# A modulation chunk multiplied inside the output projection, and the expert chunk of its place fetched earlier

**Profile.** How to read it: one execution, slowest core, us unless ns; L and a number is a source line. 1 busy time by engine, 2 the same in 40 slices (tenths; PEclk the granted TensorE clock), 3 DMA queues, 4 the chain that set the end, 5 groups by cost and what they waited for, 6 DMA issues and landing times.

```text
span 1647.0 us, 20086 instructions
## 1 busy us (share of the span) xinstructions
PE 1551.7 (94%) x8313; PEld 970.0 (59%) x8313; DVE 538.2 (33%) x905; ACT 484.5 (29%) x906; POOL 340.2 (21%) x188
## 2 busy tenths in 40 slices
PE   7999999999999999798899999999999999988976
PEld 4998888984443443243379988899744433423422
DVE  2844453633121121121168344446411212112103
ACT  3445454432112120120154545534321201201202
POOL 0454445730000000000015535468000000000000
PEclk9999999999999999999999999999999999999998
DMA  8823454389999999999995333635999999999995
GB/s 341 343 103 129 188 205 168 139 347 383 423 426 427 428 427 427 427 427 428 418 385 216 136 130 154 250 120 230 356 396 427 427 426 429 426 426 427 427 428 215
DMA packets 54834, 536.72 MB, mean 326 GB/s; under 512 B 13888, under 2 KB 14296, under 8 KB 21720
## 3 DMA queue, kind: packets, MB, share of 16 engines
q1 hardware_dynamic: 54744, 535.43, 79.2%
HBM read 533.05 MB, written 2.36 MB: 325 GB/s over the span
## 4 chain that ended last, share of the span: by engine, by line
PE 68%; DMA 25%; DVE 3%; POOL 1%; ACT 1%; issue 1%; SPq 0%; DVEq 0%; ACTq 0%
PE psum L1127 20%; PE psum L2025 17%; DMA ring<-in_w_e_down 13%; PE psum L2058 7%; DMA C<-in_w_e_down 5%; PE psum L1394 4%; DMA C<-in_w_e_gu 4%; DMA ring<-in_w_ada 4%; PE psum L1323 3%; PE psum L1985 3%; PE psum L823 3%; PE psum L1081 2%; DVE X L2253 1%; POOL WSR L1026 1%; PE psum L817 1%
## 5 line engine op out<-in xcount | busy, mean ns | idle before, releaser
L1127 PE MATMUL psum<-HTH,WSR 128*128 128x384 f32 x1408 | 379.8, 342 | 0.0
L2025 PE MATMUL psum<-ring,arena 128*64 128x512 f32 x1536 | 345.6, 596 | 26.8 <-DMA ring<-in_w_e_gu 23.8
L1026 POOL TENSOR_TENSOR WSR<-ring,WSR 128x1024 fp32r<-128x1024 f32 x88 | 210.7, 2394 | 284.7 <-ACT WSR L1413 284.7
L1127 PEld LDWEIGHTS psum<-HTH,WSR 128*128 128x128 f32 x1408 | 256.6, 188 | 13.7 <-issue 12.1
L2025 PEld LDWEIGHTS psum<-ring,arena 128*64 128x64 f32 x1536 | 112.3, 137 | 226.7 <-issue 190.6
L1127 PE MATMUL psum<-HTL,WSR 128*128 128x384 f32 x704 | 237.5, 337 | 0.0
L2058 PE MATMUL psum<-ring,arena 128*64 128x512 f32 x800 | 181.2, 596 | 20.1 <-DMA ring<-in_w_e_down 15.5
L1413 ACT ACTIVATE WSR<-ring 128x1024 fp32r<-128x1024 f32 x88 | 93.4, 1061 | 282.9 <-PE psum L1127 276.9
L2058 PEld LDWEIGHTS psum<-ring,arena 128*64 128x64 f32 x800 | 64.5, 137 | 116.3 <-issue 116.3
L1127 PEld LDWEIGHTS psum<-HTL,WSR 128*128 128x128 f32 x704 | 132.3, 188 | 0.2
L2025 PE MATMUL psum<-arena 128*64 128x512 f32 x456 | 116.2, 596 | 11.8 <-DMA C<-in_w_e_gu 5.2
(11 more groups left out here) (239 smaller groups left out, 1896.3 us busy)
## 6 DMA issues: line engine op xcount, KB each, us to landing
ring<-in_w_e_gu SPq DMA_DIRECT2D x88, 2048.0 KB, 30.1
ring<-in_w_e_down SPq DMA_DIRECT2D x48, 2048.0 KB, 33.2
ring<-in_w_ada SPq DMA_DIRECT2D x24, 2048.0 KB, 13.0
ring<-in_w_in SPq DMA_DIRECT2D x22, 2048.0 KB, 8.7
arena<-in_w_e_gu SPq DMA_DIRECT2D x18, 2048.0 KB, 31.3
arena<-in_w_e_gu SPq DMA_DIRECT2D x12, 1536.0 KB, 29.0
ring<-in_w_e_gu SPq DMA_DIRECT2D x16, 1024.0 KB, 7.7
arena<-in_w_e_down SPq DMA_DIRECT2D x8, 1536.0 KB, 24.7
```

The source lines that it names most:

```text
L1026: nc.gpsimd.tensor_tensor(WSR[:, 1, i % 2], part_src(i), WSR[:, 0, i % 2].bitcast(F32), ALU.subtract).then_inc(S["w_rest"], 1)
L1127: ins = nc.tensor.matmul(ps[:, 0:TOK], WSR[:, w, i % 2, k, :], x[:, k, :], start=(k == 0 and w == 0 and x is HTH), stop=(k == KT - 1 and w ...
L2025: ins = nc.tensor.matmul(pb[half][64 * m:64 * m + 64, :], XE[:, k, j, :], w[:, half * CH:(half + 1) * CH], start=(k == 0), stop=(k == KT - 1))
```

**Old kernel.**

| | before |
|---|---|
| median of 3 runs | 1645.3 us (1643.83 to 1646.61) |
| the profiled execution | 1648.81 us, its span 1647.0 us |
| TensorE matmul busy | 1551.7 us, 94% |
| VectorE, ScalarE, GpSimd busy | 33%, 29%, 21% |
| bytes moved | 536.72 MB, mean 326 GB/s |
| chain that ended last | PE 68%, DMA 25%, DVE 3% |

**Task.**

```python
def ada_modulation(cond, w_ada, b_ada):
    m = jax.nn.silu(cond) @ w_ada + b_ada
    return jnp.split(m[..., None, :], 6, axis=-1)

# per layer and per group of tokens
sh1, sc1, g1, sh2, sc2, g2 = ada_modulation(c, w_ada[l], b_ada[l])
mix, _ = token_mixers(rms_norm(x, norm1_g[l]) * (1 + sc1) + sh1, *mix_w, ...)   # ends in merged @ w_out
x = x + g1 * mix
x = x + g2 * expert_choice_ffn(rms_norm(x, norm2_g[l]) * (1 + sc2) + sh2, *ffn_w)

def expert_choice_ffn(h, w_router, w_gate, w_up, w_down):
    cap = EC_CAPACITY * L // N_EXPERTS
    aff = jax.nn.softmax((h @ w_router), axis=-1)
    g, idx = lax.top_k(jnp.swapaxes(aff, 1, 2), cap)      # each expert takes its tokens
    xs = jax.vmap(lambda hb, ib: hb[ib])(h, idx)
    a, u = xs @ w_gate, xs @ w_up                         # 16 experts, 1024 x 1024 each
    y = ((silu(a) * u) @ w_down) * g
    # scatter-add of y to the tokens
```

**Modification.** The product of modulation chunk 11 moves from the routing into the output projection: it is issued in the middle of the fourth of the six tiles (token tile 0, second half of the columns). Its PSUM bank changes from 1 to 5. The four products that spread the gate rows stay in the routing. The queue fetches expert chunk 9 into the place of modulation chunk 11 as soon as that is used, ahead of the first rows of the two chunks that replace the output projection's weights; before, it was issued after ONCE in the routing. Nothing is computed differently, and the bytes are the same.

```diff
@@ bank turns
         ROW_BANK = {"gr10_0": 2, "gr10_1": 3, "gr11_0": 4, "gr11_1": 5}
-        T.add("ada11", 1)
+        T.add("ada11", 5)
         T.add("mskt", 1)
@@ mixer_sync
                 for x in range(3, RING - 1):
                     if x not in OUTPUT_PLACES:
                         first_chunk(x)
+                used_up(sp, "ada11")
+                fetch(sp, RING, chunk(l, *CHUNKS[RING]))
                 assert OUTPUT_PLACES == [RING - 3, RING - 2]
                 sp.wait_ge(S["wo_rows_used"], base("wo_rows_used") + 1)
                 for x in OUTPUT_PLACES:
                     fetch_first_rows(sp, x, chunk(l, *CHUNKS[x]))
@@ mixer_tensor
-                           (0, 1): [lambda: transposed(2, 0)],
+                           (0, 1): [lambda: transposed(2, 0), lambda: ada_main(pe, l, 11)],
@@ experts_sync
                 fetch(sp, ONCE, chunk(l, *CHUNKS[ONCE]))
-                used_up(sp, "ada11")
-                fetch(sp, RING, chunk(l, *CHUNKS[RING]))
@@ experts_tensor
                 close_tile(nc.tensor.matmul(ps[32:32 + NE, 0:P], AFF[:, AT_PLACE[0], :], ident, start=True, stop=True), "aft")
-                ada_main(pe, l, 11)
                 for c in IN_ROUTING:
                     ada_gate(pe, c)
```

**Predicted.** The prediction took TensorE's order up to the experts' start, not the transfers, as the bound: 1.83 - 0.5 = +1.3 us a layer, +2.7 us in two, giving 1647.9 us, between 1644.5 and 1649.8.

**After the run.** The edit hardly moved the run time (+0.43%).

| | before | changed |
|---|---|---|
| median | 1644.4 us (9 runs) | 1651.14 us (1648.78 to 1653.36, 9 runs) |
| ratio to before | | 1.0043, 95% interval 1.0035 to 1.0052 |
| the profiled execution | 1648.81 us, span 1647.0 us | 1649.51 us, span 1647.7 us |

A forecast was written before the change was run, and what follows sets the result against it.

The forecast's parts named there:

- the early fetch gains nothing: Transfers before the experts: early chunk 9 (2 MB, about 4.9 us) fills the hole at 364 us, only widening the later one.
- The rival in the prediction: Transfers set the experts' pace, the filled hole counts fully: 3.6 us gained a layer, 1638.1 us; faster by over 0.2%: 0.11.
- the product counts in full in the output projection: Output projection, on the chain without a pause: the product of chunk 11 adds its 1.83 us, shifting all the router.
- the routing gives back 0.5 us: Routing: the removed 1.83 us ran beside VectorE's choice of tokens, so the gathering starts only some 0.5 us earlier.
- the rest keeps its length: Experts, after 409 us: what follows keeps its bytes and starts when TensorE gets there; no added time.

**Why the prediction was wrong.**

The prediction was +2.7 us, 1647.9 us, with a range up to 1649.8; the changed kernel took 1651.14 us, 6.7 us over before. The main cause of the slowdown: the product of modulation chunk 11 lengthens the output projection, where TensorE never pauses, by 2.05 us in each layer (63.5 us to 65.6 us by the same two fetches in both layers), and the routing gives back only 0.57 us for it, and not even that where TensorE's clock falls behind it. A copy of the product added to the output projection alone cost 3.7 us over two layers.

**That the early fetch gains nothing: right.** The prediction said that the 2 MB moved into the hole at 364 us only widen the next one, since from 387 us on each transfer waits for a product of the experts. The hole moved: 16 GB/s at 364 us became 426, and 262 GB/s at 386 us became 0. With the fetch put back to its old place the kernel took 1649.87 us, ratio 1.0037 (1.0023 to 1.0050) against 1.0043 (1.0035 to 1.0052), and layer 1's experts took 421.3 us against 420.9. The rival in the prediction, a gain of 3.6 us a layer, did not come.

**That the product counts in full in the output projection: right in kind, a little short.** The term was 1.83 us; it is 2.05 us, 1.85 for the eight products and 0.2 for the 24 products behind them, which went from 5.59 to 5.79 us.

**That the routing gives back 0.5 us: right at full clock, and the step that failed.** TensorE was beside VectorE there, so taking 1.83 us from it gave 0.57 us (11.80 us to 11.23 in layer 2). But the sum took TensorE's clock as given. Before, TensorE worked without a pause until the transposes and then idled once, for 1.13 us. Now it idles three times, 0.70, 0.43 and 0.94 us, with little work between, and the granted clock can fall to 1.2 GHz right there, for about 3.4 us. The first gathering then takes 2.5 to 2.9 us in place of 1.58, or the first products of the experts 3.23 in place of 1.94. A layer with the fall is 1.3 to 1.65 us longer than one without, so it turns the gift of 0.57 us into a loss of 0.8 to 1.1.

How often it falls can be counted in the profiles. In those with the lighter routing (the changed kernel twice, it with the fetch put back, and the old kernel with the product cut to one eighth) the clock fell in 5 of 8 routings. In those with a full routing (the old kernel, it with a second product in the output projection, and the changed kernel with long or short idle products, which only fill TensorE's idle time) it fell in 0 of 8. The count is small: five falls put by chance among these 16 routings would all land in the one half in 1 of 78 cases. The order of work is the same each time within a kernel; what decides in which layer the clock falls, these runs don't show. The old kernel with seven eighths of the product cut out of the routing, and nothing added, should have gained 1.2 us by its shorter routing at full clock (11.21 us against 11.80) and took 1645.68 us against 1643.64.

The mean clock of each timed execution agrees; one less this clock, times the span, is the full clock lost in it. The four kernels with the lighter routing lost 7.2 us of full clock in the mean of 35 executions, those with a full routing 5.5 us in the mean of 68: 1.8 us more (95% interval 0.9 to 2.7). Five falls in eight routings, at 1.7 us of full clock each and two routings a launch, would make it 2.1 us.

The Trainium skill, TensorE: Matmul & The Clock Gate, What's actually happening, says that the gate sets the clock by how busy the array has been of late, at either half or full rate. The trace agrees: the settled levels are 0.50 and 1.00, and the rows between are stretches in which it switched. The same page, Terms, puts the loss at the time spent at the low level times one less the granted share, here one half; each fall here lost 1.7 us of full clock by the granted clock, and 1.3 to 1.65 us of time.

**That the rest keeps its length: a term put at nothing, some 1.2 us short.** In the profiles without a fall of the clock in that step, the experts took 420.9 to 421.3 us in layer 1 with the product moved and 420.4 to 420.5 us with it in the routing; in layer 2, 450.5 to 450.6 against 449.8 to 449.9. That is some 0.6 us more in each layer, with two or three profiles on a side, too few to rule out chance. It comes with the fetch early or at its old place. Why is open.

**The sum.** Two layers: 4.1 us in the output projection, less 1.1 us in the routing, makes 3.0 us. Adding five falls in eight routings, at 1.3 to 1.65 us and two routings a launch, some 1.9 us, the estimate from the profiles is 4.9 us; with the 1.2 us of the experts it is 6.1 us. The changed kernel measured +6.7 us, ratio 1.0043 (1.0035 to 1.0052, that is 5.8 to 8.6 us), and on another occasion +3.5 us, ratio 1.0025 (1.0015 to 1.0034, 2.5 to 5.6 us). Both estimates lie between. With idle products fitted into the routing, which leave no fall of the clock there, it measured +2.7 us, ratio 1.0017 (1.0008 to 1.0026, 1.3 to 4.3 us), where the steps say 3.0 without the experts' 1.2 and 4.2 with it. The prediction also counted from 1645.3 us, the median of three executions; that of nine is 1644.4.

**What stays open.** The two measurements of the changed kernel differ by 3.2 us. More falls on the first occasion explain a part: its executions lost 7.9 us of full clock in the mean, those of the second 6.6 us. Both routings fallen in every execution would cost 2.6 to 3.3 us and lose 3.4 us of full clock; the first occasion lost only 2.2 us more than 41 executions of the kernel before (5.7 us in the mean), so its higher time is not put down to falls in the routing alone. The kernel with the longer idle products measured 7.1 us over before where its steps say 4.8, or 6.0 with the experts' share; its profile has no fall in the routing but four elsewhere. Falls outside the routing and outside the last 10 us come in six of the eight profiles, three of them in before's alone, and blur every difference of 1 to 2 us. That the falls come from the idle times is shown for the changed kernel by filling them; how much of the time they cost rests on profiles and mean clocks, since the kernel with the fill and the one without, timed side by side, overlap in their intervals.

**What to carry to other kernels.**

Work that runs beside the bottleneck costs less than its length, and work moved into a stretch where an engine never pauses costs all of it: price both ends of a move by the chain, not by the instruction. A transfer moved ahead gains nothing if a later transfer in the same queue waits for a product: look for the last place where the queue runs dry, and see whether the change moves that. When work is taken from TensorE next to a short wait, look at what idle time is left and at the granted clock of the stretch behind it, in more than one profile; the mean clock of the timed executions shows whether the profiles are typical.

**What the runs showed of the hardware that was not expected.**

- Three idle times of 0.70, 0.43 and 0.94 us within some 2.7 us, with two pairs of small transposes between, came with a fall of the granted clock in 4 of 6 routings, and two of 0.43 and 0.94 us in 1 of 2. One idle time of 1.13 us behind full work had none, in any of the four of the old kernel's order. Filled up to one of 0.94 us, none in four.
- The same kernel shows the fall in one layer and not in the other, at the same order and lengths of work. The falls began between 0.6 us before and 1.1 us after the start of the first gathering.
- Each fall lasts 3.4 us and loses 1.7 us of full clock: 1.70 to 1.71 in every one seen before the last 10 us of a launch.
- One float32 product of 384 columns with a 128x128 operand has two records in the trace and takes 0.65 us.
